# A transformer layer on 8 cores: key-unit loads on another queue, tables ahead of x, value rows of one group held back, gated chunks awaited singly

## The diff under test

The x load of the first window chunk is issued behind the five small tables, not ahead of them. Two query weights (WqB[0], WqB[1]) wait until 4 and 7 window chunks are normalised. All rope4 and K_scr loads of the key units go from SP's program to GpSimd's, and DVE waits for rope4 two operations later. The value rows of grp 1 (the second of the 16 groups) wait for PE's fourth accumulation of grp 0. PE waits for the gated chunks of a group singly, ahead of each of its first 8 matmuls.

```diff
@@ sp_program: window stage
                 if ck >= NXB:
                     e.wait_ge(n_h, ck - NXB + 1)
-                e.dma_start(out=n_xst[ck % NXB]..., in_=xT[ck]).then_inc(n_x[ck % NXB], 16)
                 if ck == 0:
                     for dst, src in ((g1T, g1T_d), (validT, valid_d), (kg_b, kg_d), (qg_b, qg_d), (iota, iota_d)):
                         e.dma_start(out=dst, in_=src).then_inc(c_in, 16)
+                e.dma_start(out=n_xst[ck % NXB]..., in_=xT[ck]).then_inc(n_x[ck % NXB], 16)
@@ sp_program: key stage
-            nu = 0
-            def key_unit():
-                p, C = nu, KEY_UNITS[nu]
-                if C < 6:
-                    if C >= 2:
-                        e.wait_ge(k_obd, KEY_UNITS.index(C - 2) + 1)
-                    e.dma_start(out=k_w[C % 2], in_=K_scr[:, 2 * C:2 * C + 2, :]...).then_inc(k_wl[C % 2], 16)
-                if p:
-                    e.wait_ge(k_obd, p)
-                e.dma_start(out=rope4, in_=ropeT[:, 4 * C:4 * C + 4, :]).then_inc(k_rp, 16)
-                return nu + 1
             for t in range(NKV):
                 if t >= 2:
                     e.wait_ge(k_xbd, t - 1)
...
                     e.wait_ge(a_fin, 16)
-                    nu = key_unit()
-                if t >= 2 and t % 2 == 0:
-                    nu = key_unit()
-                if t >= 3 and t % 2 == 1 and (t - 1) // 2 in WSLOT:
-                    nu = key_unit()
-            while nu < 16:
-                nu = key_unit()
@@ gp_program
             e.dma_start(out=Wkw..., in_=wkvB).then_inc(y_w, 16)
+            e.wait_ge(n_h, 4)
             e.dma_start(out=WqB[0]..., in_=wqB[0]).then_inc(q_w, 16)
+            e.wait_ge(n_h, 7)
             e.dma_start(out=WqB[1]..., in_=wqB[1]).then_inc(q_w1, 16)
...
+            e.wait_ge(a_fin, 16)
+            for p, C in enumerate(KEY_UNITS):
+                if C < 6:
+                    if C >= 2:
+                        e.wait_ge(k_obd, KEY_UNITS.index(C - 2) + 1)
+                    e.dma_start(out=k_w[C % 2], in_=K_scr[:, 2 * C:2 * C + 2, :]...).then_inc(k_wl[C % 2], 16)
+                if p:
+                    e.wait_ge(k_obd, p)
+                e.dma_start(out=rope4, in_=ropeT[:, 4 * C:4 * C + 4, :]).then_inc(k_rp, 16)
@@ gp_program: value_rows(grp, j)
                     if grp < 2:
                         e.wait_ge(t_gd[grp], 64)
+                        if grp:
+                            e.wait_ge(e_vm, 4)
@@ pe_program: second expert stage
                 e.wait_ge(e_v[gsl], 16 * GRP * (grp // 2 + 1))
-                e.wait_ge(e_at, GRP * (grp + 1))
                 for tt in range(8):
                     for oc in range(4):
...
                         for j in range(GRP):
+                            if tt == 0 and oc == 0:
+                                e.wait_ge(e_at, GRP * grp + j + 1)
                             ins = e.matmul(bank(k % 8), AT[gsl][:, j, tt * 128:(tt + 1) * 128], ...)
@@ dve_program: keys_a(p)
-                e.wait_ge(k_rp, 16 * (p + 1))
                 own.settle()
                 own.mark(e.tensor_tensor(kg3, raw3, kg_b..., ALU.mult))
                 own.mark(e.tensor_tensor(k_sqt, raw, raw, ALU.mult))
                 own.settle()
+                e.wait_ge(k_rp, 16 * (p + 1))
```

More of the change, by code:

```diff
@@ L449, in sp_program @@
                     e.wait_ge(n_h, ck - NXB + 1)
-                e.dma_start(out=n_xst[ck % NXB].rearrange("p a b -> p (a b)"), in_=xT[ck]).then_inc(n_x[ck % NXB], 16)
                 if ck == 0:
@@ L453, in sp_program @@
                         e.dma_start(out=dst, in_=src).then_inc(c_in, 16)
+                e.dma_start(out=n_xst[ck % NXB].rearrange("p a b -> p (a b)"), in_=xT[ck]).then_inc(n_x[ck % NXB], 16)
                 if ck >= 5:
@@ L470, in sp_program @@
             e.dma_start(out=Wst.rearrange("p a b -> p (a b)"), in_=wkvB).then_inc(k_ws, 16)
-            nu = 0
-            def key_unit():
-                p, C = nu, KEY_UNITS[nu]
-                if C < 6:
-                    if C >= 2:
-                        e.wait_ge(k_obd, KEY_UNITS.index(C - 2) + 1)
-                    e.dma_start(out=k_w[C % 2], in_=K_scr[:, 2 * C:2 * C + 2, :].rearrange("p a b -> p (a b)")).then_inc(k_wl[C % 2], 16)
-                if p:
-                    e.wait_ge(k_obd, p)
-                e.dma_start(out=rope4, in_=ropeT[:, 4 * C:4 * C + 4, :]).then_inc(k_rp, 16)
-                return nu + 1
             for t in range(NKV):
@@ L564, in gp_program @@
                 e.dma_start(out=WA[h % 2].rearrange("p a b -> p (a b)"), in_=wA[h]).then_inc(a_w[h % 2], 16)
+            e.wait_ge(a_fin, 16)
[3 more added lines that the diff above has]
+                        e.wait_ge(k_obd, KEY_UNITS.index(C - 2) + 1)
+                    e.dma_start(out=k_w[C % 2], in_=K_scr[:, 2 * C:2 * C + 2, :].rearrange("p a b -> p (a b)")).then_inc(k_wl[C % 2], 16)
+                if p:
+                    e.wait_ge(k_obd, p)
+                e.dma_start(out=rope4, in_=ropeT[:, 4 * C:4 * C + 4, :]).then_inc(k_rp, 16)
             e.wait_ge(k_kt, 32)
```

## The program it belongs to

```python
def reference(x, ...):
    h = rms_norm(x, norm1_g)
    qa, ka, va, qb, kb, vb = split(h @ w_in)
    out_a = dilated_window_attention(qa, ka, va)      # 8 heads, window of 3,072 tokens round the core's own
    qb = apply_rope(rms_norm(qb, q_norm_g)); kb = apply_rope(rms_norm(kb, k_norm_g))
    out_b = softmax(qb @ kb.T * scale) @ vb           # 8 query heads, 2 key heads, all 8,192 tokens
    x = x + concat(out_a, out_b) @ w_out
    # PEER: per token and head the 16 best of 128*128 experts, gates by softmax
    xn = rms_norm(x, norm2_g)
    q = xn @ w_query                                  # scores with sub_keys, top-16 of sums, gates
    x = x + (gelu(xn @ U.T) * G) @ V                  # G: dense [token, 16384] matrix of the gates
    return rms_norm(x, final_norm_g)
```

## The kernel as it stood

| | before |
|---|---|
| time, median of 3 runs | 3775.43 us (3775.36 to 4073.91) |
| the profiled execution's own time | 3773.1 us |
| its span, slowest core | 3771.6 us (cores: 3758.3 to 3771.6) |
| busy PE / DVE / ACT / POOL | 92% / 47% / 37% / 4% |
| DMA rate, mean | 115 GB/s |
| chain that ended last: PE, DMA, DVE, ACT, issue | 79%, 5%, 5%, 5%, 4% |

### Its profile

The page is one execution under the profiler, slowest core; times in us unless marked ns, Lnnn a source line. Parts: engine busy times, 40 slices in busy tenths (PEclk is TensorE's granted clock), DMA queues, the critical chain, the costliest instruction groups (busy, mean ns, idle before and its releaser), DMA issues.

```text
span 3771.6 us, 66418 instructions; the slowest of 8 cores (3758.3 to 3771.6 us)
## 1 busy us (share of the span) xinstructions
PE 3467.2 (92%) x24344; PEld 1914.1 (51%) x24344; DVE 1769.7 (47%) x4666; ACT 1385.1 (37%) x1871; POOL 148.8 (4%) x285
## 2 busy tenths in 40 slices
PE   3997999986769999999999999999979999999998
PEld 1455778763336666654455444554434444444443
DVE  3653333355630100031487778877624444444445
ACT  2412333356759999962144333343220000000002
POOL 0000000000000000000000000000100000000000
PEclk7998999997879999999999999999989999999999
DMA  8602211145540010034365666656986676776773
GB/s 212 198 1 46 42 30 31 24 147 208 191 154 13 2 35 13 2 107 101 75 143 112 142 148 154 144 126 138 209 182 173 147 157 136 149 161 132 154 153 121
DMA packets 230234, 434.77 MB, mean 115 GB/s; under 512 B 144160, under 2 KB 146080, under 8 KB 217248
## 3 DMA queue, kind: packets, MB, share of 16 engines
q0 software_dynamic: 40464, 170.44, 26.2%
q1 hardware_dynamic: 189456, 260.08, 22.3%
HBM read 512.27 MB, written 88.63 MB: 159 GB/s over the span
## 4 chain that ended last, share of the span: by engine, by line
PE 79%; DMA 5%; DVE 5%; ACT 5%; issue 4%; SPq 1%; another core or an unknown queue 1%; DVEq 0%; ACTq 0%; POOL 0%; POOLq 0%
PE psA L910 20%; PE psA L941 12%; PE psB L941 12%; PE psA L786 5%; PE psB L810 4%; PE psA L849 3%; ACT arena L1086 3%; PE psA L650 2%; PE psA L657 2%; PE psB L650 2%; PE psB L657 2%; PE psB L895 2%; PE psB L730 2%; PE psA L861 2%; DMA arena<-xT 1%
## 5 line engine op out<-in xcount | busy, mean ns | idle before, releaser
L910 PE MATMUL psA<-arena 128*128 128x512 bf16 x4096 | 933.0, 380 | 23.5 <-ACT arena L1146 19.9
L910 PEld LDWEIGHTS psA<-arena 128*128 128x128 bf16 x4096 | 392.0, 99 | 445.9 <-issue 30.2
L1086 ACT ACTIVATE arena<-psA 128x1024 bf16<-128x1024 f32 x512 | 507.1, 1023 | 52.0 <-PE psA L786 26.6
L941 PE MATMUL psA<-arena 128*128 128x512 bf16 x2048 | 454.0, 380 | 31.8 <-DVE arena L1537 31.8
L941 PE MATMUL psB<-arena 128*128 128x512 bf16 x2048 | 452.5, 379 | 0.0
L1168 ACT ACTIVATE arena<-arena 128x2048 bf16<-128x2048 f32 x8 | 15.3, 1910 | 902.9 <-DVE arena L1567 902.9
L1146 ACT ACTIVATE arena<-psA 128x512 bf16<-128x512 f32 x256 | 152.3, 596 | 518.6 <-PE psA L910 476.3
L941 PEld LDWEIGHTS psA<-arena 128*128 128x128 bf16 x2048 | 199.6, 98 | 278.4 <-issue 41.4
L810 PEld LDWEIGHTS psB<-arena 128*128 128x128 bf16 x4096 | 274.6, 98 | 129.4 <-issue 10.0
L941 PEld LDWEIGHTS psB<-arena 128*128 128x128 bf16 x2048 | 200.4, 98 | 241.6
L810 PE MATMUL psB<-arena 128*128 128x129 bf16 x4096 | 319.3, 221 | 2.8 <-DVE arena L1407 1.4
(11 more groups left out here) (194 smaller groups left out, 3870.3 us busy)
## 6 DMA issues: line engine op xcount, KB each, us to landing
arena<-xT SPq DMA_DIRECT2D x32, 2048.0 KB, 10.1
arena<-UT_l POOLq DMA_DIRECT2D x128, 512.0 KB, 7.1
arena<-V_l POOLq DMA_DIRECT2D x128, 512.0 KB, 18.5
act_d<-arena SPq DMA_DIRECT2D x128, 256.0 KB, 7.0
Gd<-arena SPq DMA_DIRECT2D x8, 4096.0 KB, 21.5
arena<-act_d SPq DMA_DIRECT2D x128, 256.0 KB, 4.0
arena<-Gd SPq DMA_DIRECT2D x128, 256.0 KB, 4.8
arena<-wA POOLq DMA_DIRECT2D x8, 1536.0 KB, 13.0
```

Source lines behind the costliest of these rows:

```text
L910: ins = e.matmul(bank(half), UT[c % NU][:, dk, :], h2T[:, dk, half * 512:(half + 1) * 512], start=(dk == 0), stop=(dk == 15))
L941: ins = e.matmul(bank(k % 8), AT[gsl][:, j, tt * 128:(tt + 1) * 128], Vc[gsl][j][:, oc * 512:(oc + 1) * 512], start=(j == 0), stop=(j == G ...
L1086: e.activation(out=bE[n % 3], in_=psA[:, (n % 2) * 1024:(n % 2 + 1) * 1024], func=AF.Exp, scale=SCALE).then_inc(b_e, 1)
```

## Timing with the edit

Faster: a run takes 1.3% less time than it did.

| | before | after |
|---|---|---|
| run times compared | 3775.36 to 3776.57 us | 3725.39 to 3730.12 us |
| ratio, 95% interval | | 0.9873 [0.9851, 0.9896] |
| span of the profiled execution, slowest core | 3771.6 us | 3728.7 us |
| spans of the eight cores | 3758.3 to 3771.6 us | 3695.9 to 3728.7 us |

The change makes the kernel about 47 us faster, 1.3%; 99 us were forecast.

A forecast was written before the change was run, and what follows sets the result against it. PE does 92% of the span's work, so only stretches where PE stands could be won. Four terms, 22 + 36 + 18 + 23 = 99 us off 3775, gave 3676 us, between 3648 and 3712.

The forecast's parts named there:

- First step, the start: Start of the kernel: two 2 MB query weights moved behind x, at 12 us each, take about 22 us off.
- Some of which may come back: Start of the kernel: part of the 22 us may be lost when the moved weights meet x later; no size given.
- Second step, the key stage: Key stage: x, issued freely, hides behind ACT's work, ending most of ACT's 66.0 us of waits; 36 us off.
- a rotary table from a slower queue: Key stage: rope4 from a slower queue, with DVE's two units in some step pairs, gives back part; 36 us remain.
- Third step, the end of the first expert stage: End of first expert stage: holding the second group's value rows removes PE's 18.7 us wait; net 18 us off.
- Fourth step, the boundaries: The 15 group boundaries, 1.75 us each: seven matmuls now cover nearly all of PE's wait for gated chunks; about 23 us.
- The strongest way to the other side: Late rope and K_scr loads cancel x's gain, held rows come late; 45 us left, about 3730 us; within 2%: 0.11.

## Looking back

### Why the prediction was wrong: four gains seen, but the loads that were moved met other loads

The time was forecast at 3676 us (3648 to 3712), with 0.88 on faster by over 2%; the kernel took 3725 to 3730 us, 1.3% faster. The direction was right; 47 of 99 us came.

**The main cause.** The waits that were aimed at went or shrank, but the loads moved out of them slowed other loads where they landed, and that cost was under-sized. Counted on the mean core, of the 99 us about 14 were lost in the window stage, 14 in the key stage and 19 in the two expert stages, around the value rows. The largest single loss is a wait of PE of 20.7 us in the first of the 16 groups. The gate load that DVE needed landed 38.3 us after its issue, with 4 MB of held value rows and 4 MB of accumulator loads in flight; in the old kernel, beside the accumulator loads alone, the same load took 13.4 us.

**First step, the start: 22 us forecast, 7.7 measured.** The forecast was that two query weights, moved behind x, free 22 us. They did, together with the reordered tables: PE's first window projection started at 46.6 us and not 69.1. No run separates the two, but the tables are 0.2 MB and the weights 4 MB. "Some of which may come back" was the mis-sized term, put at nothing in the sum. Each 2 MB weight, issued at 69.9 and 103.7 us, met a load of x, which then took 19 and 26 us where 9 is the median. With both weights held until all window chunks were normalised, the projections ended at 160.1 us and not 175.5: these two had taken 15 us back. The estimate of 12 us for each weight was of the right size; it fell due where they landed.

**Second step, the key stage: 36 forecast, 21.6 measured.** That x would hide behind ACT's work was right: ACT's 66 us of waits for it vanished, and with the key units' loads moved alone in the old kernel the stage gained 21.1 us. The step that missed is the size of what "a rotary table from a slower queue" gives back. The table is loaded only when DVE has finished with the last one, and it used to be issued just ahead of a piece of x on SP's queue. Now it landed 4.6 to 5.0 us after issue in the median (3.3 to 3.8 before, on the three cores read), and in 7.6 to 8.9 us where a 2 MB piece of x had been issued less than 3 us ahead of it. DVE waited 19.9 us for it, and PE 45.7 us for DVE. With the table loaded just once, which leaves out the angles of 15 of the 16 units, the stage was 17.1 us shorter still: 38.7 us in all, the forecast 36.

**Third step, the end of the first expert stage: 18 net forecast.** The stall of 18.7 us went as forecast, and PE began the second expert stage 23.8 us earlier relative to the first. But the cost of holding the second group's value rows back until PE's fourth accumulation, taken as about 6 us, was a wait of 19.5 to 22.6 us on every core. The eight value-row loads were issued 7 us into the first group, on top of the 4 MB of accumulator loads. The load of gates in flight then landed after 36 to 44 us on the eight cores, DVE waited 31 to 34 us for it before it added again, and PE ran out of banks. The accumulator loads don't do that alone: without value rows beside them the same load landed in 12 to 18 us (in the old kernel, in the changed kernel without the hold, and with a longer hold), and PE stood for at most 5 us behind it. With the value rows issued one by one it landed in 23 to 33 us, and PE's wait in the first group was 9 us in the mean. The forecast asked whether 24 us of loads fit into a group of 55 us. They do. It should have asked whether DVE had enough chunks in hand to outlast them. A hold until the 14th accumulation in place of the 4th moved the stall on: five of eight cores now stood for 16.5 to 20.5 us at once later in the first group or at the start of the second, and the time stayed (median 3732 us). Without any hold the 16 groups were 19 us shorter and the stage ahead of them 27 us longer, so the hold was worth 8 us net and not 18.

**Fourth step, the boundaries: 23 forecast, right by itself.** With the single waits alone in the old kernel the 16 groups took 881.3 us, not 906.3: 25 us. In the changed kernel about 18 to 19 are left (the groups took 2.2 us more than before, with a stall of 20.8 in the mean). On the two slowest cores 11 to 12 us more went in ten waits of up to 3 us for DVE's adds, and the time is that of the slowest core. With the value rows of each group issued one by one these waits vanished and the groups were 16.8 us shorter (3714 us in all): the burst of eight made them.

**The strongest way to the other side** was that the rotary tables land so late that DVE loses what x gained, and the held rows are late for the second group; 45 us left, about 3730 us. It came to the right time by luck, for partly the wrong reason. DVE did not lose all that x gained, and the start gave 8 and not 22; the held rows were not awaited by PE in their own group, and hurt the group before.

What stays open: how the DMA engines share their time between the two queues, so that a gate load takes 13 to 18 us beside the accumulator loads, about 34 beside the burst and 36 to 44 beside both. Also open is why the burst leaves small waits on some cores and none on others, and, in the window stage, what the tables' new place is worth by itself.

The Trainium skill, *DMA: Bandwidth & Descriptors*, under "Issuing engines are not separate DMA queues", says that transfers started from SP, ACT or GpSimd share the same 16 DMA engines, and that using several issuers only saves the time to issue, which is usually small. The traces agree on the sharing: the rotary table from GpSimd's queue landed in 4.6 to 5.0 us in the median, later than the 3.3 to 3.8 us of before. In the key stage, though, the split did pay, 21 us, since a wait in SP's program no longer kept x from being issued; there the measurement decides.

Its section "Queues, rings and completion order" says that each DMA engine takes turns between its queues at the granularity of packets. That would favour the queue with large packets, if the packets that the profile counts are those of the page. In the stalled stretch of after (2790 to 2845 us) GpSimd's queue moved 4.19 MB in 1,152 packets and SP's 7.19 MB in 7,070; 5,914 of all 8,224 packets were under 512 bytes, and so at least 4,700 of SP's. The counts fit the rule; no run here changed the packet size, so the rule as cause is not shown.

### What to carry to other kernels

When a transfer is moved out of one wait, look at what is in flight where it lands, and ask who must get data there and how many buffers it has in hand; the total of bytes against the stage's length says little. Issue a large prefetch in pieces over the stage that hides it: here, with eight 512 KB loads in a burst, a small load of another queue took up to 34 us to land in the later groups of the slowest core; with the same loads spread out it took up to 14, and the stage was 17 us shorter. A load that an engine needs right after it has freed the only buffer should not lie behind a stream of 2 MB pieces on the same DMA engines.

### What the runs showed of the hardware

- Loads on one queue can slow a load of another that is already issued. A 256 KB gate load landed in 36.3 to 44.4 us beside eight value-row loads of GpSimd's queue and the 4 MB of accumulator loads ahead of it, and in 13.4 to 18.0 us beside the accumulator loads alone.
- The *issue* can stand too. SP's instruction for a 256 KB load took 0.32 us when its queue was free, 8.2 to 12.3 us behind the accumulator loads (kernel before, eight cores), and 21.2 us with the value rows in flight as well; in order behind it, everything else of SP waited too.
- Five of those rows, 5.2 us apart, still left a 20.8 us stand beside the accumulator loads.
- The cores don't exchange data, yet their spans drifted apart: within 13 us before, 33 us after, with equal programs.
